# A hybrid decoder layer on eight cores: x sent first, weight copies moved, sums with one operand each, down banks opened one by one

## The edit

The columns of x begin at a multiple of 16 elements (16 columns of gains and padding in place of 8), and the parameter block is padded likewise. Both halves of x are sent before the second weight unit; that unit and the third wait for the first half to land, and the parameters and the other units for the second half. The copy of the second unit's high half stands behind all eight chunks of x. During the eight rows after the output projection one weight copy is left of four (behind the seventh row), and three are moved into the pass of squares behind the rows; only one query chunk is multiplied while the rows arrive, not two. Two of the copies around the feed-forward rows are moved likewise. Each key's high half is copied one step earlier. The sums of x and of the output projection have one operand, with one more add on VectorE; for the mean and the variance VectorE adds the three chunks, where TensorE had summed three operands. Each of the four banks of the down product is opened at its first product instead of all four ahead of them. The filling products ahead of the feed-forward rows are 23, not 20.

```diff
--- before.py
+++ after.py
...
@@ -84,7 +87,7 @@
           [c for j in range(NS_) for c in (Z_C + j, Z_X + j, Z_B + j)]
 Y_ORDER = [5, 6, 7, 0, 1, 2, 3, 4]
 VG = 2
-FILL = {("pt", 4): 4, ("up", 0, 0): 20}
+FILL = {("pt", 4): 4, ("up", 0, 0): 23}
 UP = [(j, e) for j in range(KF) for e in range(2)]
 NDOWN = KF
 DOWN_TAIL = 3
...
@@ -375,10 +380,13 @@
 
             load(0)
             sp.dma_start(x_gained[:, 0:X_HALF], x[:, 0:X_HALF]).then_inc(x_in[0], 16)
+            sp.dma_start(x_gained[:, X_HALF:X_GAINS + KD * W], x[:, X_HALF:X_GAINS + KD * W]).then_inc(x_in[1], 16)
+            sp.wait_ge(x_in[0], 16)
             load(1)
-            sp.dma_start(x_gained[:, X_HALF:KD + KD * W], x[:, X_HALF:KD + KD * W]).then_inc(x_in[1], 16)
+            load(2)
+            sp.wait_ge(x_in[1], 16)
             sp.dma_start(par_const[:, :], par).then_inc(par_in, 16)
-            for u in range(2, 5):
+            for u in range(3, 5):
                 load(u)
             sp.dma_start(mem_raw, mem).then_inc(mem_in, 16)
             sp.dma_start(maps_raw[:, :], maps).then_inc(maps_in, 16)
@@ -464,12 +472,11 @@
                 if k % (KD // 2) == 0:
                     sc.wait_ge(x_in[k // (KD // 2)], 16)
                 hi("x", hs[:, 0, k, :], xs[:, k, :], x_gain[:, k:k + 1])
-                if k == KD // 2 - 1:
-                    weights_hi(1)
+            weights_hi(1)
             for k in range(KD):
-                if 3 <= k < KD - 1:
+                if k >= 3:
                     sc.wait_ge(x_added, k - 2)
-                dst = x_total if k == 0 else x_last if k == KD - 1 else scratch(k, W)
+                dst = x_total if k == 0 else scratch(k, W)
                 nc.scalar.activation(dst, xs[:, k, :], ACT.Square).then_inc(x_squared, 1)
                 if k == 2:
                     weights_hi(2)
@@ -534,8 +541,8 @@
 
             for c in range(KD + VG):
                 following(*(("k", c) if c < KD else ("v", 0, c - KD)))
-                if c >= 3:
-                    key_hi(c - 3)
+                if c >= 2:
+                    key_hi(c - 2)
                 if c in (0, 2):
                     sconv_hi(1 + c // 2)
 
@@ -549,7 +556,6 @@
                     done(sc, ("v", half, b))
                     hi("v", v_s[:, 0, b, half * D // 2:(half + 1) * D // 2], bank(("v", half, b))[:, :], mem_col[:, b:b + 1])
 
-            key_hi(KD - 1)
             for i in range(NP_):
                 map_hi(i)
             for g in range(VG, 2 * VG):
@@ -558,7 +564,7 @@
 
             for j in range(NC_):
                 sc.wait_ge(centred, j + 1)
-                nc.scalar.activation(vbuf[:, j, 0:TE], conv[:, j, :], ACT.Square).then_inc(conv_squared, 1)
+                nc.scalar.activation(vbuf[:, 0, 0:TE] if j == 0 else scratch(j, TE), conv[:, j, :], ACT.Square).then_inc(conv_squared, 1)
             values_hi(0)
             root_guess("var", CONF, TE)
             following("out", 1)
@@ -570,16 +576,16 @@
                 sc.wait_ge(conf_out, j + 1)
                 hi("y", y_s[:, 0, NP_ + j, :], conv[:, j, :])
 
-            def results(name, n, post, later):
+            def results(name, n, post, later, alone=1):
 
                 for c in range(KD):
                     if c < KD - 1:
                         later(c)
                     job = (name, c)
                     done(sc, job)
-                    if 3 <= c < KD - 1:
+                    if 3 <= c < KD - alone:
                         sc.wait_ge(added[name], c - 2)
-                    dst = total[:, 0:n] if c == 0 else squares[:, 0, 0:n] if c == KD - 1 else scratch(c, n)
+                    dst = total[:, 0:n] if c == 0 else squares[:, 0, 0:n] if c == KD - alone else scratch(c, n)
                     nc.scalar.activation(dst, bank(job)[:, 0:n], ACT.Square).then_inc(squared[name], 1)
                     nc.scalar.activation(ys[:, c, 0:n], bank(job)[:, 0:n], ACT.Copy, scale=gain(post, c)).then_inc(free(job), 1)
                 later(KD - 1)
@@ -602,11 +608,13 @@
 
 
             tables(LN_SET)
-            results("out", TE, "mix_post_norm", next_unit([("out", c) for c in range(2, KD)] + [("v", 1, 0)]))
+            results("out", TE, "mix_post_norm", next_unit([("out", c) for c in range(2, KD)] + [("v", 1, 0)]), 0)
             following("v", 1, 1)
             root_guess("sum_mix", D, TE)
-            ahead = {0: ("v", 1, 2), 3: ("v", 1, 3), 5: ("q", 0), 7: ("q", 1)}
-            rows_hi("out", "att", "xattn_pre_norm", lambda c: following(*ahead[c]) if c in ahead else None)
+            ahead = {6: ("v", 1, 2)}
+            after_rows = {0: ("v", 1, 3), 4: ("q", 0), 7: ("q", 1)}
+            rows_hi("out", "att", "xattn_pre_norm", lambda c: following(*ahead[c]) if c in ahead else None,
+                    lambda c: following(*after_rows[c]) if c in after_rows else None)
 
 
             def query_hi(c):
@@ -660,9 +668,10 @@
                 if n == PAIR_PT + PAIR_PV - 2:
                     following("o", 1)
 
-            results("o", TE, "xattn_post_norm", next_unit([("o", c) for c in range(2, KD)] + [("up", *UP[0]), ("up", *UP[1])]))
+            results("o", TE, "xattn_post_norm", next_unit([("o", c) for c in range(2, KD)] + [("up", *UP[0])]))
             root_guess("sum_o", D, TE)
-            rows_hi("o", "ffn", "ffn_pre_norm", between=lambda c: following("up", *UP[2]) if c == 5 else None)
+            after_rows = {1: ("up", *UP[1]), 6: ("up", *UP[2])}
+            rows_hi("o", "ffn", "ffn_pre_norm", between=lambda c: following(*after_rows[c]) if c in after_rows else None)
 
 
             def newest_taps(j):
@@ -810,9 +819,8 @@
             ve.wait_ge(x_in[0], 16)
             for k in range(KD):
                 lo("x", k, hs[:, 1, k, :], xs[:, k, :], hs[:, 0, k, :], x_gain[:, k:k + 1])
-                if k == KD // 2 - 1:
-                    second_half(1)
-            for k in range(1, KD - 1):
+            second_half(1)
+            for k in range(1, KD):
                 ve.wait_ge(x_squared, k + 1)
                 if k > 1:
                     ve.wait_ge(x_added, k - 1)
...
@@ -845,7 +855,16 @@
                         do(nc.vector.scalar_tensor_tensor(dst, src, w, sums[k % 2], ALU.mult, ALU.add))
                     if k == TAPS - 1:
                         settle()
-                        nc.vector.tensor_tensor(conv[:, j, :], conv[:, j, :], sums[0], ALU.add).then_inc(conv_out, 1)
+                        if j == 0:
+                            nc.vector.tensor_tensor(conv[:, j, :], conv[:, j, :], sums[0], ALU.add).then_inc(conv_out, 1)
+                        else:
+                            ve.wait_ge(conv_out, j)
+                            if j > 1:
+                                ve.wait_ge(conv_summed, j - 1)
+                            chain(nc.vector.tensor_tensor(sums[0], conv[:, j, :], sums[0], ALU.add))
+                            nc.vector.tensor_copy(conv[:, j, :], sums[0]).then_inc(conv_out, 1)
+                            so_far = conv[:, 0, :] if j == 1 else conv_sum
+                            nc.vector.tensor_tensor(conv_sum, so_far, sums[0], ALU.add).then_inc(conv_summed, 1)
 
             def take(dst, job, first, by):
 
@@ -992,6 +1011,11 @@
                     ve.wait_ge(centred, j)
                 nc.vector.scalar_tensor_tensor(conv[:, j, :], bank("mean")[:, 0:TE], -1.0 / CONF, conv[:, j, :],
                                                ALU.mult, ALU.add).then_inc(centred, 1)
+            for j in range(1, NC_):
+                ve.wait_ge(conv_squared, j + 1)
+                if j > 1:
+                    ve.wait_ge(var_added, j - 1)
+                nc.vector.tensor_tensor(vbuf[:, 0, 0:TE], vbuf[:, 0, 0:TE], scratch(j, TE), ALU.add).then_inc(var_added, 1)
             values_lo(0)
             rsqrt(scratch(1, TE), "var", CONF, TE)
             for j in range(NC_):
...
@@ -1032,7 +1056,7 @@
                         ve.wait_ge(h_added[name], c - 1)
                     nc.vector.tensor_tensor(total[:, :], total[:, :], scratch(c, TE), ALU.add).then_inc(h_added[name], 1)
 
-            add_squares("out", TE)
+            add_squares("out", TE, 0)
             rsqrt(scratch(1, TE), "sum_mix", D, TE)
             new_rows("out", TE, E0, lambda c: lo("att", c, hs[:, 1, c, 0:TE], xs[:, c, E0:W], hs[:, 0, c, 0:TE], gain("xattn_pre_norm", c)))
             add_row_squares("att")
@@ -1243,7 +1267,7 @@
             z_first = lambda c: Z_FIRST[c]
             for n, c in enumerate(Z_ORDER):
                 if n == SUM_X_AT:
-                    column_sums("sum_x", [(x_total, x_added, KD - 2), (x_last, x_squared, KD)], W)
+                    column_sums("sum_x", [(x_total, x_added, KD - 1)], W)
                 if n == SUM_MEM_AT:
                     column_sums("sum_mem", [(total[:, 0:M], mem_added, KD - 1)], M)
                 project("in", [(c,)], halves(hs), lo_ready["x"] if n == 0 else None, W, first=z_first)
@@ -1278,9 +1302,9 @@
                         ins.then_inc(unit_used, 1)
 
```

(46 more changed lines are left out.)

## The computation

```python
def rms_norm(x, g):
    x32 = x.astype(jnp.float32)
    y = x32 * lax.rsqrt(jnp.mean(x32 * x32, axis=-1, keepdims=True) + EPS)
    return (y * g.astype(jnp.float32)).astype(x.dtype)
...
def conformer_conv(a, gate, w_dw, b_dw, ln_g, ln_b):
    v = a * jax.nn.sigmoid(gate)
    v = causal_dwconv(v, w_dw) + b_dw          # 31 taps
    v = layer_norm(v, ln_g, ln_b)
    return jax.nn.silu(v)
...
def reference(x, mem, ...):
    mem_n = rms_norm(mem, mem_norm)
    for l in range(DEPTH):                     # DEPTH = 1
        h = rms_norm(x, mix_pre_norm[l])
        z = h @ w_in[l]
        zp, za, zg, zb, zc, zx = jnp.split(z, split_at, axis=-1)
        ya = pool_mixer(zp, pool_maps[l], pool_scale[l])
        yb = conformer_conv(za, zg, conf_dw_w[l], conf_dw_b[l], conf_ln_g[l], conf_ln_b[l])
        yc = short_gated_conv(zb, zc, zx, sconv_w[l])
        y = jnp.concatenate([ya, yb, yc], axis=-1) @ w_out[l]
        x = x + rms_norm(y, mix_post_norm[l])
        h = rms_norm(x, xattn_pre_norm[l])
        y = cross_attention(h, mem_n, xattn_wq[l], xattn_wk[l], xattn_wv[l], xattn_wo[l])
        x = x + rms_norm(y, xattn_post_norm[l])
        h = rms_norm(x, ffn_pre_norm[l])
        y = conv_ffn(h, ffn_w_up[l], ffn_conv_w[l], ffn_w_down[l])
        x = x + rms_norm(y, ffn_post_norm[l])
    return x
```

## Where the time went without the edit

| what | value |
|---|---|
| time, median of 3 runs | 427.39 us (427.34 to 427.42) |
| the profiled execution's own time | 427.02 us |
| its span, slowest core (core 7) | 425.2 us |
| TensorE products busy | 397.5 us (93%) |
| GpSimd / ScalarE / VectorE busy | 303.2 / 246.7 / 223.8 us |
| DMA moved | 69.15 MB, mean 163 GB/s |

### Its profile

How to read it: one execution, slowest core, us unless ns; L and a number is a source line. 1 busy time by engine, 2 the same in 40 slices (tenths; PEclk the granted TensorE clock), 3 DMA queues, 4 the chain that set the end, 5 groups by cost and what they waited for, 6 DMA issues and landing times.

```text
span 425.2 us, 7443 instructions; the slowest of 8 cores (421.7 to 425.2 us)
## 1 busy us (share of the span) xinstructions
PE 397.5 (93%) x2842; PEld 374.3 (88%) x2842; DVE 223.8 (53%) x552; ACT 246.7 (58%) x433; POOL 303.2 (71%) x144
## 2 busy tenths in 40 slices
PE   0999989989999969999999999999999999999994
PEld 0899989987899869989999999999999998888883
DVE  0639999977521993573129654445555447000006
ACT  3789536434796357563755886556656655533323
POOL 2569999996559557522691798888888884998830
PEclk9999999999999989999999999999999999999998
DMA  7984454785437553711275366645555654676002
GB/s 200 331 307 150 158 192 152 219 226 153 144 102 214 180 150 102 197 48 52 72 217 161 99 202 195 196 166 185 198 173 183 191 184 115 185 211 197 0 2 100
DMA packets 19188, 69.15 MB, mean 163 GB/s; under 512 B 2128, under 2 KB 2384, under 8 KB 19024
## 3 DMA queue, kind: packets, MB, share of 16 engines
q1 hardware_dynamic: 19152, 68.67, 52.6%
HBM read 67.61 MB, written 1.05 MB: 161 GB/s over the span
## 4 chain that ended last, share of the span: by engine, by line
PE 71%; DVE 17%; ACT 6%; issue 3%; DMA 3%; SPq 0%; DVEq 0%; ACTq 0%
PE bank L1205 23%; PE bank L1206 23%; PE bank L1207 23%; DVE bank L845 5%; DMA x_gained<-x 3%; ACT pair L436 2%; DVE hs L798 2%; DVE x_gained L1022 1%; PE bank L1238 1%; PE bank L1324 1%; DVE bank L933 1%; DVE ys L1014 1%; DVE bank L889 1%; DVE split L796 1%; DVE work L886 1%
## 5 line engine op out<-in xcount | busy, mean ns | idle before, releaser
L403 POOL TENSOR_TENSOR pair<-raw,pair 128x1024 fp32r<-128x1024 f32 (+1 forms) x123 | 292.1, 2390 | 103.8 <-ACT pair L436 103.4
L436 ACT ACTIVATE pair<-raw 128x1024 fp32r<-128x1024 f32 x123 | 129.8, 1059 | 102.6 <-PE bank L1207 99.4
L1205 PE MATMUL bank<-hs,pair 128*128 128x258 f32 (+3 forms) x552 | 161.2, 292 | 17.8 <-DVE hs L798 15.8
L1206 PE MATMUL bank<-hs,pair 128*128 128x258 f32 (+3 forms) x552 | 159.1, 288 | 0.0
L1207 PE MATMUL bank<-hs,pair 128*128 128x258 f32 (+3 forms) x552 | 158.2, 287 | 0.0
L1205 PEld LDWEIGHTS bank<-hs,pair 128*128 128x128 f32 x552 | 106.5, 193 | 20.4 <-issue 12.6
L1206 PEld LDWEIGHTS bank<-hs,pair 128*128 128x128 f32 x552 | 106.7, 193 | 0.1
L1207 PEld LDWEIGHTS bank<-hs,pair 128*128 128x128 f32 x552 | 106.8, 193 | 0.0
L1205 PE MATMUL bank<-split,pair 128*128 128x258 f32 (+1 forms) x192 | 54.5, 284 | 1.6 <-DVE split L796 1.6
L1207 PE MATMUL bank<-split,pair 128*128 128x258 f32 (+1 forms) x192 | 54.2, 282 | 0.0
L1206 PE MATMUL bank<-split,pair 128*128 128x258 f32 (+1 forms) x192 | 54.1, 282 | 0.0
(11 more groups left out here) (129 smaller groups left out, 414.7 us busy)
## 6 DMA issues: line engine op xcount, KB each, us to landing
raw<-w_up SPq DMA_DIRECT2D x44, 512.0 KB, 3.8
raw<-w_down SPq DMA_DIRECT2D x22, 512.0 KB, 3.8
raw<-w_in SPq DMA_DIRECT2D x17, 512.0 KB, 9.8
raw<-wk SPq DMA_DIRECT2D x8, 512.0 KB, 3.8
raw<-wv SPq DMA_DIRECT2D x8, 512.0 KB, 3.6
raw<-w_out SPq DMA_DIRECT2D x8, 512.0 KB, 4.4
raw<-wq SPq DMA_DIRECT2D x8, 512.0 KB, 4.5
raw<-wo SPq DMA_DIRECT2D x8, 512.0 KB, 3.7
```

The costliest lines, as they stand in the source:

```text
L403: nc.gpsimd.tensor_tensor(pair[:, u % PAIRS, 1, 0:n], raw[:, u % RAWS, 0:n], pair[:, u % PAIRS, 0, 0:n].bitcast(F32), ALU.subtract).then_i ...
L436: nc.scalar.activation(pair[:, u % PAIRS, 0, :], raw[:, u % RAWS, :], ACT.Copy).then_inc(hi_done, 1)
L1205: nc.tensor.matmul(dst, sh, mh, start=first, stop=False)
L1206: nc.tensor.matmul(dst, sh, ml, start=False, stop=False)
```

## Measured

New time over old: 0.9864, so faster.

The changed kernel takes 421.66 us, the median of 6 runs (421.08 to 422.31), beside 427.41 us for the kernel before on the same chip. The ratio is 0.9864, with a 95% interval of 0.9851 to 0.9876: 5.75 us, or 1.36%, faster. The profiled execution's cores span 415.9 to 419.6 us; those of the kernel before spanned 421.7 to 425.2 us.

The account below looks back on a forecast made before the run. TensorE was taken to bound the kernel, busy 397.5 of 425.2 us. The terms 2.0 - 0.8 + 1.1 + 1.7 + 3.0 + 0.5 - 0.5 + 0.8 = 7.8 us took 427.4 to 419.6, range 415.5 to 424.5.

Parts of the forecast that it names:

- Rows: Rows after the output projection: one weight copy instead of four ends them some 5 us sooner, 3.0 us net gained.
- Start: Up to the first sum: x's halves ahead of the second weight unit, first product near 9.2, about 2.0 us gained.
- The prediction's way to the other side: Second and third weight units stall TensorE by 6 us, GpSimd's subtractions still block the last rows: 428.5 us; slower 0.05.
- Half speed until about 19.8 us either way: At the kernel's beginning, the clock is granted at half speed until about 19.8 us, with or without the change.
- VectorE from 35 to 87 us: Convolution: VectorE, the tighter engine there, gets extra adds and a copy when a chunk ends, 0.8 us lost.
- Key split early: One key split earlier removes most of the stall behind the weight copy at 96.08, 1.1 us gained.
- Mean and variance: The sums for these shrink from six passes to two, 0.87 us each, 1.7 us gained together.
- Output's sum: After the output projection's rows: the extra add before this sum hides behind a weight copy on ScalarE, no loss counted.
- Later: Copy gone ahead of second root gains 0.5, weight copies beside feed-forward sum cost 0.5, opening down banks singly gains 0.8.

## Afterwards

### Why the time fell, and where the prediction held

The main cause: GpSimd no longer stops VectorE in the rows after the output projection. In the kernel before, ScalarE copied four weight units during those eight rows, each copy released a GpSimd subtraction of 2.4 us, and VectorE's operations that read two tiles in SBUF did not end until the subtraction did (three stretches of 2.36, 2.52 and 4.88 us for one, one and two operations that otherwise take 0.4 to 0.5). With this part of the change alone (one copy of the four left among the rows, three moved behind them, one query chunk beside the rows) the kernel took 421.97 us, a ratio of 0.9864 (0.9833 to 0.9895), which is that of the whole change. With ScalarE's four copies left where they were, one query chunk beside the rows and only GpSimd's subtractions held back, the rows end 9.4 us after the root instead of 17.3, the time is 422.61 us and the ratio 0.9876; so the copies were not the cause, the subtractions were. By the Trainium skill, page "SBUF — State Buffer", section "Who interferes with whom", a VectorE instruction with two SBUF inputs contends with a GpSimd instruction that reads SBUF, because its second input comes through a read interface that the two share, and which of them waits is decided by the order of issue; with at most one SBUF input it does not contend. The traces agree in both: VectorE's adds of SBUF and PSUM ran at 0.50 us beside GpSimd at work, where the low half took 2.33.

Point by point:

- Rows: "with one copy instead of four the rows end some 5 us sooner" held, with 5.9: 17.3 us after the root before, 11.4 after the change, and the last row did still meet a subtraction (2.33 us). The net of 3.0 was too small; it was 4.6. The term left out the clock. On the slowest core before, TensorE idled 1.86 and 1.51 us in the last rows, the granted clock then fell to 0.54 from 157 to 160 us, and 16 products were made in those 3 us where 27 were made in the next 3, at full clock: 11 products at about 0.11 us, 1.2 us. All eight cores lost the clock there, five of them for about twice as long. After the change the wait is 0.26 or 0.27 us and the clock stays full on all eight.
- Start: this step failed. I put the first product near 9.2 us, and 2.0 us less up to the first sum that would stay. By the median of the eight cores the first product came at 9.3 us (9.7 before), and the sum of x, at 19.20 us, no sooner than before (19.25): the wait for the second half of x, 0.5 to 1.3 us, is gone, and a wait for the second weight unit has come, 0.2 to 2.5 us on seven of eight cores. Behind it ScalarE waits 0.8 to 1.8 us for the sixth unit. Loads held until x has landed leave the queues nearly empty: 18 to 98 GB/s from 9.0 to 11.25 us, where they move 339 to 364 on the slowest core without the holds. With the padding and the held loads alone, and nothing else of the change, the kernel is slower than before, 1.0019 (1.0003 to 1.0035), and the changed kernel without the two holds has 0.9818 (0.9802 to 0.9835) against 0.9864 (0.9851 to 0.9876), 2.0 us less. The prediction's way to the other side had this mechanism, units that come late, with 6 us for it. The 11.03 us from which I started was that of one core; the cores range from 8.7 to 11.0 us before and from 8.8 to 10.6 after.
- "Half speed until about 19.8 us either way": this was one core too. By the distance of the products (0.24 us, then 0.13) full pace came between 13.3 and 19.7 us on the eight cores before and between 12.5 and 17.1 us after. That the slowest core had 19.7 before and 17.1 after makes up about 1.1 of the 1.8 us by which its first sum was sooner (0.43 is the first product's, 0.3 the difference of the waits), and it is luck, as the two ranges overlap. The half speed is read from that distance; the clock column of the profile has 1.00 there.
- VectorE from 35 to 87 us: 0.8 lost was right for the engine itself, 0.73 between the marks at 35 and 87 us. What it did to TensorE was missed: its wait grew from 1.32 to 2.24 us, and on the slowest core the clock fell to 0.57 in the four us behind it. 13 fewer products than the 36 at full clock, at about 0.11 us, are 1.4 us. With the mean's extra adds taken out (421.13 us, ratio 0.9847) the wait was 1.43 us and the clock stayed full. The Trainium skill, page "TensorE: Matmul & The Clock Gate", section "Part 1: The HAM clock gate", has the clock fall to 1.2 GHz after idle time. The traces agree in part: all eight cores had the wait of 2.23 to 2.25 us, and behind it the clock fell on four (their spans are 417.4 to 419.6 us) and stayed full on four (415.9 to 417.6 us); behind waits of 1.31 to 1.46 us, on 40 cores of five kernels, it never fell. What decided between the cores with the same wait stays open, so this loss is partly chance.
- Key split early: 1.1 us gained was expected, 0.7 came (the wait before the values fell from 1.06 to 0.34). The stall was not ended wholly because the keys' own last split then stood in its place.
- Mean and variance: 1.7 was right, 5.42 us from the mean's start to the variance's end before and 3.67 after, that is 1.75. But 0.9 of it went to a new wait, shown as 0.72 us in the trace (from the mean's start to the output projection's it is 5.27 us before and 4.39 after, a gain of 0.88): the output projection opens three banks at once, one of them held by the first block of values until its low half is written, and that low half did not come sooner (VectorE began it at 111.00, before at 110.96). That the bank is the cause follows from the kernel's bank plan and these starts; it was not tried.
- Output's sum: the extra add was to hide behind ScalarE's weight copy. On ScalarE it did, roughly (the root ends 139.51 instead of 139.23); TensorE waited 1.0 us for it, in a stretch where it was not needed sooner.
- Later: the copy gone ahead of the second root gave 0.42 for 0.5 (from the start of the last squares of the attention's output to the first up product 6.45 us before, 6.03 after). The wait of the first up result grew from 0.38 to 0.94 us, a loss of 0.56 for 0.5. The wait of 0.83 us before the down product, against 0.8, is gone: in the ten us around it TensorE was busy 9.17 before and 10.00 after, and from the last up product to the first down product it is 1.11 us before and 0.12 after.
- Not in the prediction: the 264 down products take 61.12 us instead of 61.70, on all eight cores, and 61.2 in the kernel with the padding and the held loads alone, but 61.7 in both changed kernels without it (the rows' part alone, and GpSimd's subtractions held). So 0.5 of the 0.6 us goes with the padding of x and the parameters, as the order of the first loads lies 300 us back; this was not tried by itself.

So the sum of 7.8, held against the marks of the slowest cores, was 1.5 too high at the start (0.46 was left of 2.0 at the 35 us mark), 1.4 for the clock before the keys, 0.9 for the bank, 0.4 for the keys' split and 0.2 for the output's sum, and too low by 1.6 for the rows and by 0.7 behind the first up product (0.96 for 0.3): 7.8 - 4.4 + 2.3 = 5.7, as the last mark has it (5.69), beside a measured 5.75. That 421.66 us lies inside the stated range of 415.5 to 424.5 is in part luck, as the errors had both signs.

What the change does apart from the rows is worth nothing measurable (the rows' part alone has the same ratio, to within 0.3%). On the slowest cores its gains behind the start (0.7 + 1.75 + 0.42 + 0.99 + 0.58 = 4.4 us) are nearly eaten by VectorE's longer work and the half clock behind it (0.7 + 1.4), the wait for the bank (0.9), the output's sum (0.2) and the slower up products with their longer first wait (0.6), 3.8 us in all; the held loads leave no more than 0.5 us of the start, and none by the median.

### What to carry to other kernels

In a stretch where VectorE works on the critical path with two operands in SBUF, look at what GpSimd runs beside it: an operation of its own of 0.45 us may cost 2.4. Ask what releases GpSimd and move that release behind the stretch, or hold GpSimd alone, but not so long that its own results come late. Sending one tensor first is one thing, holding the others until it has landed is another: order them in the queue and let the queue stay full. And do not take a start, or a loss of clock, from the slowest core alone: loads land at times that differ by 2 us from core to core, and the same wait cost the clock on four cores of eight.

### What the runs showed of the hardware

Two VectorE operations behind two back-to-back GpSimd subtractions did not wait for both: the seventh and eighth row's low halves were begun at 151.67 beside subtractions from 151.31 to 156.26. TensorE got the seventh at 154.11, between the end of the first subtraction and that of the second, and the eighth at 156.60. So VectorE's operation slips in where one subtraction ends, and the next one of VectorE's meets the second subtraction.

Eight cores that load at once are not alike: the same first product came at 8.7 us on one core and 11.0 on another in one execution, and the order changed from run to run. By the median over cores four kernels stand at 33.0, 33.7, 35.2 and 32.1 us at one mark, in another order than by the slowest core alone; but three kernels with the same start differ by 0.5 us in that median (33.0, 33.5 and 33.2), so the first two are not separated.

The granted clock can differ between cores that run the same program and wait the same time: behind a wait of 2.23 to 2.26 us it fell on 7 of 16 cores, in two kernels, and behind 1.31 to 1.46 us on none of 40.

With x and the parameters padded to multiples of 16 columns, products of 128x512 with operands from `pair` and `split` came 2 ns sooner each (61.2 or 61.1 us for 264, instead of 61.7) and products of 128x258 with operands from `hs` and `pair` 0.3 ns later, on all eight cores.
